# GpSimd makes part of the first weight panel's low parts in a two-layer transformer kernel

### What does this kernel compute?

```python
def layer_norm(x, g, b):
    mu = jnp.mean(x, axis=-1, keepdims=True)
    var = jnp.mean(jnp.square(x - mu), axis=-1, keepdims=True)
    return (x - mu) * lax.rsqrt(var + LN_EPS) * g + b

for layer in range(2):
    mix = attention(h @ w_in[layer]) @ w_out[layer]     # layer 0: differential, with a norm per head
    h = layer_norm(ALPHA * h + mix, ln1_g[layer], ln1_b[layer])
    h = layer_norm(ALPHA * h + jnp.square(relu(h @ w_up[layer])) @ w_down[layer], ln2_g[layer], ln2_b[layer])
# second block
q_k_v_gates = rms_norm(h, l0_attn_norm) @ l0_w_in       # and so on
```

### What was edited?

At six of the seven turns GpSimd makes chunks of the first panel's low part: all four ahead of the two output projections, chunks 2 and 3 at the four norms. VectorE leaves them out (16 subtractions in all) and, before the second panel's first chunk, waits until the first panel is complete. GpSimd's list of turns comes ahead of the clearing of its blocks (`blk`).

```diff
+POOL_CHUNKS = [[] if norm is None and TURNED[n] == "h" else list(range(CHUNKS)) if norm in (None, "heads") else [2, 3]
+               for n, norm in enumerate(NORMED)]
...
             def lower(name, rel, i2=0, steps=range(CHUNKS)):
 
                 slot = (FIRST[name] + rel) % 2
+                if rel == 1 and steps[0] == 0 and POOL_CHUNKS[NEXT.index(name)]:
+                    dve.wait_ge(lo_ready, CHUNKS * (FIRST[name] + 1))
                 for c in steps:
...
                 if norm not in (None, "heads"):
                     lower(name, 0, steps=[0, 1])
                     lows(0)
-                    lower(name, 0, steps=[2])
                     residual(norm[0], 1, 1)
                     variance(1)
-                    lower(name, 0, steps=[3])
                     normalize(1, norms, norm[1])
+                elif POOL_CHUNKS[call]:
+                    lows(0)
                 else:
                     lower(name, 0, steps=[0])
                     lows(0)
                     lower(name, 0, steps=[1, 2, 3])
+                if norm in (None, "heads"):
                     if TURNED[call] == "o":
...
+            def lower_first(call):
+
+                name = NEXT[call]
+                slot = FIRST[name] % 2
+                for c in POOL_CHUNKS[call]:
+                    pool.wait_ge(hi_ready, CHUNKS * FIRST[name] + c + 1)
+                    pool.wait_ge(lo_ready, CHUNKS * FIRST[name] + c)
+                    at = slice(c * CH, (c + 1) * CH)
+                    g.tensor_tensor(ring_lo[:, slot, at], ring[:, slot, at], ring_hi[:, slot, at].bitcast(F32),
+                                    ALU.subtract).then_inc(lo_ready, 1)
...
+            turns = 0
             for (step, arg), meets in zip(SCHEDULE, MEETS):
                 if step == "attend":
                     stage_pairs(arg)
+                elif step == "turn":
+                    lower_first(turns)
+                    turns += 1
```

### What does the profiler show before the change?

One profiled execution on the slowest core, in us unless ns is written; L12 is line 12 of the kernel. 1 busy time (PEld: TensorE's weight loads), 2 busy tenths in 40 slices (PEclk: granted clock), 3 DMA queues, 4 the chain that ended last, 5 costly groups with the idle time before them and its releaser, 6 DMA issues.

```text
span 2343.1 us, 24410 instructions
## 1 busy us (share of the span) xinstructions
PE 2071.3 (88%) x7378; PEld 1194.7 (51%) x7378; DVE 1424.3 (61%) x2979; ACT 876.4 (37%) x2140; POOL 1003.6 (43%) x1080
## 2 busy tenths in 40 slices
PE   7889999899999988798978999896999998778776
PEld 6668887678868643453433443342445443223222
DVE  3574555464566579874576664476846548684445
ACT  4544544554534432662223252223335223222222
POOL 0100000100000047677567556656755756777774
PEclk9999999999999999999999999998999999999998
DMA  8425545245535679999999999999999999999997
GB/s 307 176 90 180 196 161 198 72 153 179 190 133 197 246 318 409 348 398 412 414 410 408 416 408 413 411 414 394 405 417 406 413 412 386 411 409 410 409 409 309
DMA packets 172555, 752.62 MB, mean 321 GB/s; under 512 B 19184, under 2 KB 19472, under 8 KB 152864
## 3 DMA queue, kind: packets, MB, share of 16 engines
q0 software_dynamic: 148640, 544.05, 58.6%
q1 hardware_dynamic: 22224, 198.37, 22.6%
q10 hardware_dynamic: 1584, 8.91, 1.0%
HBM read 750.18 MB, written 4.22 MB: 322 GB/s over the span
## 4 chain that ended last, share of the span: by engine, by line
PE 47%; DMA 21%; DVE 13%; POOL 8%; issue 8%; ACT 2%; DVEq 1%; POOLq 0%; SPq 0%; ACTq 0%
PE ps L999 12%; DMA Z<-u,experts 10%; DMA Z<-v,experts 9%; PE ps L730 8%; PE ps L731 8%; PE ps L732 8%; DVE Z L2064 5%; PE ps L1019 5%; POOL Z L2420 4%; POOL Z L2435 3%; POOL ring L2435 1%; DMA ring<-panels 1%; DMA ring<-v,experts 1%; PE ps L1076 1%; DVE ring_lo L1875 1%
## 5 line engine op out<-in xcount | busy, mean ns | idle before, releaser
L999 PE MATMUL ps<-Z 128*128 128x512 f32 x1792 | 850.7, 620 | 159.7 <-DMA Z<-v,experts 96.6
L2064 DVE CUSTOM_DVE_ANT_0 Z<-Z,ps 128x1024 f32<-128x1024 f32 x512 | 612.1, 1219 | 410.7 <-DMA Z<-u,experts 404.5
L999 PEld LDWEIGHTS ps<-Z 128*128 128x128 f32 x1792 | 335.6, 196 | 633.9 <-issue 393.1
L2420 POOL DMA_INDIRECT Z<-u,experts x512 | 487.8, 953 | 284.5 <-issue 135.5
L2435 POOL DMA_INDIRECT Z<-v,experts x448 | 427.8, 955 | 261.7 <-PE ps L999 152.8
L1875 DVE TENSOR_TENSOR ring_lo<-ring,ring_hi 128x1024 fp32r<-128x1024 f32 x212 | 247.9, 1221 | 195.2 <-ACT ring_hi L1312 194.9
L1488 ACT ACTIVATE hdot<-hdot 128x4 f32<-128x4 f32 x128 | 26.3, 205 | 655.9 <-DVE hdot L2064 655.8
L730 PE MATMUL ps<-ring_hi,xT_lo 128*128 128x512 f32 x592 | 237.7, 402 | 14.4 <-DVE xT_lo L1934 9.2
L1019 PE MATMUL ps<-ring,o 128*128 128x512 f32 x528 | 232.3, 593 | 2.0 <-issue 2.0
L731 PE MATMUL ps<-ring_lo,xT 128*128 128x512 f32 x592 | 232.5, 393 | 0.0
L732 PE MATMUL ps<-ring_hi,xT 128*128 128x512 f32 x592 | 232.5, 393 | 0.0
(11 more groups left out here) (285 smaller groups left out, 2146.5 us busy)
## 6 DMA issues: line engine op xcount, KB each, us to landing
ring<-panels SPq DMA_DIRECT2D x106, 1024.0 KB, 5.0
ring<-panels SPq DMA_DIRECT2D x37, 2048.0 KB, 10.4
Z<-u,experts POOLq DMA_INDIRECT x512, 13.0
Z<-v,experts POOLq DMA_INDIRECT x448, 13.3
Z<-panels SPq DMA_DIRECT2D x3, 2048.0 KB, 22.5
gain<-gains ACTq DMA_DIRECT2D x4, 1024.0 KB, 4.8
bias_lines<-bias_line POOLq DMA_DIRECT2D x1, 3072.0 KB, 13.8
gain<-gains ACTq DMA_DIRECT2D x5, 512.0 KB, 6.7
```

Of the source, the lines that this page charges most:

```text
L999: last = mm(ps[:, c, :], diag[s], vrow[s][:, c * NC:(c + 1) * NC], start=slot == 0, stop=slot == SLOTS - 1 or n == SUMMED[-1] - 1)
L2064: v.tensor_tensor_reduce(out=row, in0=row, in1=dotted, scale=1.0, scalar=0.0, op0=ALU.mult, op1=ALU.add, accum_out=hdot[:, t, slot:slot + 1])\
L2420: g.indirect_dma_start(out=urow[s], out_offset=None, in_=(u0, u1)[layer], in_offset=bass.IndirectOffsetOnAxis(ap=experts[:, t, slot:slot + ...
```

### How long did it take before?

| | before |
|---|---|
| time, median of 3 runs | 2344.18 us (2343.15 to 2344.76) |
| span of the profiled execution | 2343.1 us |
| TensorE busy | 2071.3 us (88%) |
| VectorE busy | 1424.3 us (61%) |
| ScalarE busy | 876.4 us (37%) |
| GpSimd busy | 1003.6 us (43%) |
| weight chunks' subtractions on VectorE (L1875) | 212 x 1.2 us, from 8.7 to 742.2 us |

### What was predicted before the run?

Where the change acts, TensorE is fed chunk by chunk, and only what ends a wait counts. About 0 at three norms, -2.2, +2.5 and +0.5 us sum to about +1 us; with handover allowance 2346 us, range 2341 to 2354 us.

### Did it help?

New time over old: 1.0056, so slower.

The kernel after took 2359.38 us (median of 4 runs, 2356.68 to 2360.58), the kernel before 2344.27 us beside it: slower, ratio 1.0056, interval 1.0044 to 1.0068, which is 10 to 16 us. The profiled execution is the shortest of the four: its span is 2355.1 us, 12.0 more than the 2343.1 of before.

What follows compares the result with a forecast made beforehand.

Steps and rivals of the forecast that it cites:

- Same: Whole kernel: its time counts as neither faster nor slower than the kernel before; chance 0.57.
- slower: Whole kernel: it takes longer than the kernel before; chance 0.33.
- "+0.5 us" ahead of the first output projection: Ahead of the first output projection: casts are early, but VectorE's second panel waits for GpSimd's fourth chunk, +0.5 us.
- The way to slower that was named, at 0.3: Heads and two norms: GpSimd and VectorE's two-input work stop each other, 6.6 us, some 2352 us in all; chance 0.3.
- That no row of before shows the lock: Profile of the kernel before: said to have no row showing the exclusive lock that the Trainium skill states.
- GpSimd's duration, 2.2 us estimated: GpSimd's subtraction of one chunk: two reads in turn, 2.2 us from its copy times, bounds 1.0 and 2.7 us.
- The second output projection, +2.5 us: Ahead of the second output projection: GpSimd's four chunks end at 474.1, TensorE wants the fourth at 471.6, +2.5 us.
- Three norms at about 0 and the last at -2.2 us: Norms: GpSimd's chunks end about when VectorE's did, about 0 at three; at the last, two chunks leave VectorE's chain, -2.2 us.

### Why was the prediction wrong?

The forecast was 2346 us, 1.8 more than before, in a range of 2341 to 2354 us; measured were 2359.4 us, 10 to 16 us slower. "Same" was held the likeliest case (0.57), slower had 0.33.

**The main cause.** VectorE operations with two SBUF inputs that begin while GpSimd subtracts two SBUF tensors stand still until that GpSimd instruction ends, and ahead of the first output projection, where VectorE scales the attention heads, this is on the path. The profiled execution grew by 12.0 us, and 8.8 of them lie between the meeting of the engines after the first attention and the first norm; there a 16-column product takes 2.35 in place of 0.18 us and the first token tile's eight scalings 6.17 in place of 2.19. Three GpSimd subtractions whose results nobody reads, added to the kernel before, lengthen that stretch by 8.7 us and the kernel by 5 to 10. With GpSimd held back until the scalings are done, in the otherwise whole change, the scalings take 2.19 us again and the stretch loses 4.6 of its 8.8 us; the other 4.2 us are GpSimd's pace. The two costs overlap: the stop alone costs 8.7 us, the pace alone 4.2, and both together 8.8. GpSimd's first three chunks end at 138.5 us, before the scalings do at 140.0, and TensorE's timeline then shows no wait for a chunk. Some 1 to 2 us of this are TensorE's lower clock after its wait: with the change at this place alone, more filler products that kept the granted clock at 1.00 let the first norm begin 0.5 us and end 1.2 us earlier.

**The step that failed: "+0.5 us" ahead of the first output projection.** GpSimd makes all four chunks of 128x1024 there. The forecast counted only that the fourth is late, and took VectorE's scalings as free to run beside GpSimd. Measured there: +8.8 us, because the scalings were stopped.

**The way to slower that was named, at 0.3, was the right one, and its price too small.** It said that GpSimd and VectorE's two-input work stop each other, with one whole chunk of 2.2 us at the head scalings and one at each of two norms, 6.6 us, and so a time of 2352 us. Three of GpSimd's instructions met VectorE at the head scalings; the first stopped the 16-column product for 2.2 us, and the scalings grew by 4.0 us. The two norms behind output projections cost 1.4 and 1.6 us. The Trainium skill's "SBUF — State Buffer" (section SBUF: two separate sides) describes an exclusive lock on a port pair, held for a whole instruction, between GpSimd and VectorE operations with two SBUF inputs when GpSimd reads SBUF. The traces agree: 2.35 us of VectorE beside a chunk of 2.3 to 2.5 us.

**That no row of before shows the lock was wrong.** The trace of the kernel before has such rows. GpSimd's copies, timeline of the kernel before:

```profile
74.52 0.40 POOL L2405 COPY Z<-pj 128x256 f32 x1 [22.57 <-DMA fb_row<-fbias]
74.86 1.42 POOL L2406 COPY Z<-pj 128x256 f32 x1
76.22 1.40 POOL L2405 COPY Z<-pj 128x256 f32 x1
...
751.12 0.62 POOL L2472 COPY ranks<-pj 128x512 f32<-128x512 f32 x1 [1.24 <-DVE pj L1974]
```

VectorE, timeline of the kernel before:

```profile
74.79 2.56 DVE L1875 TENSOR_TENSOR ring_lo<-ring,ring_hi 128x1024 fp32r<-128x1024 f32 x2 [1.91 <-ACT ring_hi L1312]
...
751.15 0.86 DVE L1969 TENSOR_TENSOR Z<-pj,cst 128x256 f32<-128x256 f32 x1
...
754.08 0.43 DVE L1969 TENSOR_TENSOR Z<-pj,cst 128x256 f32<-128x256 f32 x1 [1.17 <-ACT pj L1368]
```

The same copy takes 0.40 us alone and 1.4 us beside VectorE's two subtractions; the same VectorE product takes 0.43 us alone and 0.86 us where a GpSimd copy began 0.03 us ahead of it (751.12 and 751.15). The sign is that instructions of one form differ in length. One of the stopped copies is also in the mean of 481 ns for 256 elements from which the forecast worked out GpSimd's speed.

**GpSimd's duration, 2.2 us estimated: right.** Measured are 2.33 us back to back and 2.49 with a semaphore between, inside the bounds of 1.0 to 2.7. The Trainium skill's "GPSIMD Engine Reference" (section Elementwise — side-by-side cycle accounting) has 4497 ns for an addition of 2,048 elements; half of it, 2.25 us, is an estimate that the trace agrees with.

**The second output projection, +2.5 us: right in mechanism, too small in size.** Measured +3.6, and +3.4 with GpSimd used there alone: the forecast set GpSimd's four chunks against the times at which TensorE wants them; they took 2.49 rather than 2.2 us, and four times 0.29 make up the difference. TensorE waits 0.8 to 1.0 us before every chunk.

**Three norms at about 0 and the last at -2.2 us: wrong by 5 us in all.** At each of the four norms GpSimd makes two of the first panel's four chunks, and VectorE leaves them out. They measured +1.4, +0.2, +1.6 and -0.4. At the first and third, GpSimd's two chunks took 5.68 us and not 4.4, and TensorE's last chunk came later by that. GpSimd is stopped as well: the second of the two chunks took 3.16 us at the first norm, where it began at 174.40 while a normalization step of VectorE was under way. At the last norm the two subtractions did leave the path, but VectorE's timeline of the kernel after shows where the gain went:

```profile
704.24 1.89 DVE L1777 SCALAR_TENSOR_TENSOR h<-h,stat,gain 128x1024 f32<-128x1024 f32 x1
...
706.28 2.08 DVE L1741 TENSOR_TENSOR stat<-stat 128x1 f32<-128x1 f32 x1
```

These two were 1.28 and 0.16 us: the 2.4 us saved by leaving out two subtractions of 1.2 us were given back, with 2.5 us.

**What stays open.** The other three runs of the kernel after lie 2.2 to 3.9 us above the profiled one. The stretch between the last norm and the first gather varies by up to 8 us between executions with TensorE's granted clock over it (0.98 to 0.92), and nothing here ties that clock to the change. It took 2.4 us less in the profiled execution after (0.98) than in the one before (0.96). Without these the difference of the two is 14.4 us, near the 15.1 us of the medians. The parts timed by themselves (the chunks ahead of the first output projection 4 to 8 us, all others 5 to 11) have wide intervals, and why the first part's time, 5.6 us by the medians, is below its stretch of 8.3 us is not shown.

### What carries over to other kernels?

Before work is moved from VectorE to GpSimd, ask which VectorE instructions run beside it and where their inputs lie. Here those with two SBUF tensors, however small, stood until the GpSimd instruction ahead of them ended (up to 2.2 us for a 128x1024 subtraction), and each of three GpSimd subtractions in a row stopped VectorE once. VectorE work with an input from PSUM was not stopped; work with one SBUF input mostly was not, with one exception below. Look for it in a profile by long instructions rather than by waits: VectorE's busy sum did not fall although 19.5 us of work had been taken from it. Where a consumer takes a chunk every 1.4 us, a helper at 2.5 us a chunk cannot carry the whole panel.

### What did the runs show that was not expected?

Which operations are stopped depends on their inputs. At the second norm GpSimd's two subtractions ran from 363.77 to 366.17 and from 366.31 to 368.70 us, and VectorE's timeline of the kernel after reads:

```profile
364.44 0.68 DVE L1758 SCALAR_TENSOR_TENSOR h<-h,ps 128x512 f32<-128x512 f32 x1
365.19 0.69 DVE L1760 BATCH_NORM_STATS2 bstat<-h 128x6 f32<-128x512 f32 x1
...
366.31 3.47 DVE L1777 SCALAR_TENSOR_TENSOR h<-h,stat,gain 128x1024 f32<-128x1024 f32 x1
```

With one input from PSUM, or a single input, the time is the usual one; with two SBUF inputs 1.28 become 3.47 us, 2.4 of them until GpSimd's end at 368.70. An operation with one SBUF tensor can be stopped too: in the run with three added GpSimd subtractions that nobody reads, a multiply-by-constant of 16 columns lasted 2.23 in place of 0.17 us. One of a single column was not stopped: at the first norm of the kernel after it took 0.15 us at 172.72, while GpSimd's chunk ran from 171.88 to 174.26 us. Where the line lies between the two is not shown.

TensorE's clock fell to the lower of its two levels in its 7 us of idling at the head scalings (0.53 granted over 139 to 145.5 us), yet keeping it at 1.00 with fillers moved the first norm's start by 0.5 us only, and its end by 1.2. At the last norm the kernel after has a granted clock of 1.00 over 714 to 720 us, after idling 0.89 us, where the kernel before had 0.55 over 700 to 707, after 2.38 us. That does not show a gain of the change: with the change at the head scalings alone, where VectorE makes that norm's chunks as before, TensorE idled 2.38 us there too and was granted 1.00 over 709 to 716 us.
